# One weight pass for the second prompt tile and the sample tile, placed behind the sample tile's mLSTM

## The edit

Tile 1 no longer has a pass over `w_out` and `peer_wq` of its own: after its mLSTM the kernel goes to the sample attention at once, and after the sample mLSTM one pass serves tiles 1 and 2, with both routed chunk by chunk. Only tile 0's gathers can then run before that; they are spread anew (`U_PROJ`, `V_PAGES`, `HEAD_KINDS`, `V_OUT`, `PE_PLAN`). Products of 64 sample rows are split in two halves of 256 columns, written to partitions 0 to 63 and 64 to 127; the sample attention's score products are cut from a zero-padded 128 columns accumulated twice to two of 64. Tile 1's residual rows are no longer stored to HBM and read again.

```diff
-V_MID = [56, 128]
-PE_GROUPS = (18, 0, 18)
-PE_LATE, NDIAG = 8, 8
-PE_PLAN = (0, 2, 3, 3, 10)
+U_PROJ = 100
+HEAD_KINDS = ("p", "v", "p", "p")
+V_PAGES, V_OUT = (4, 2, 3), 16
+PE_GROUPS = (12, 24)
+PE_LATE, NDIAG = 12, 8
+PE_PLAN = (4, 4, 4, 12)
...
 def gather_order():
...
+    kinds = ["v"] * (DEC_B * sum(V_PAGES)) + list(HEAD_KINDS) * MH + ["v"] * V_OUT + ["p"] * PE_GROUPS[1]
+    rows = [(kind, 0, c) for c, kind in enumerate(kinds)]
+    order = [("u", 0, c) for c in range(COLS[0])] + rows[:-PE_LATE]
     end = len(order)
+    order += [o for c in range(PE_LATE) for o in (rows[c - PE_LATE], ("u", 1, c))]
+    order += [("u", 1, c) for c in range(PE_LATE, COLS[1])]
+    order += [("u", 2, c) for c in range(COLS[2])]
     order += [("v", t, c) for t in (1, 2) for c in range(COLS[t])]
...
 # w_in for tiles 1 and 2 (PE)
+                        if t and i < NFULL:
+                            for k in range(KS * s, KS * s + KS):
+                                for x in range(2):
+                                    last = nc.tensor.matmul(ps[64 * x:64 * x + 64, banks[1], 0:HC], XTS[:, k, :],
+                                                            RING[:, s, k - KS * s, HC * x:HC * x + HC], start=(k == 0), stop=(k == KT - 1))
...
 # sample attention (PE)
                 for hp in range(2):
-                    last = nc.tensor.matmul(ps[:, 6, :], QB[:, hp], KTG[:, hp], start=(hp == 0), stop=(hp == 1))
+                    last = nc.tensor.matmul(ps[half[hp], 6, :], QB[:, hp, half[hp]], KTG[:, hp], start=True, stop=True)
...
 # sample attention, DVE, in each of eight sequences
-                        take(8)
+                        take(V_PAGES[0])
...
-                        take(2)
+                        take(V_PAGES[1])
...
-                        take(6)
+                        take(V_PAGES[2])
...
 # w_out, then peer_wq for tiles 1 and 2 (PE)
+                for n in range(16):
+                    both_out_part(n // 4, n % 4)
...
+                for c in range(4):
...
+                    for s in range(NSLOT):
...
+                        for j in range(4):
+                            for k in range(KS):
+                                last = nc.tensor.matmul(ps[:, 4 + j // 2, 192 * (j % 2):192 * (j % 2) + 192], RING[:, s, k, j * P:j * P + P], HT[:, KS * s + k, :],
...
+                    row_step()
+                    both_scores(c)
+                    for x in range(PE_PLAN[c] - 1):
                         row_step()
...
 # routing of tiles 1 and 2 (DVE)
                 for c in range(4):
+                    for u in (1, 2):
+                        dve.wait_ge(a_sc, 4 + 2 * c + u)
...
+                        route_pair(u, c)
...
+                        if c >= 2:
+                            take(3)
```

More of the change, by code:

```diff
@@ L589, in _ @@
                     sp.dma_start(new_kv, kv).then_inc(st_kv, 16)
[L590 to L597, removed]
+                    sp.dma_start(s_rows[0].rearrange("b s a h d -> (b s) (a h d)"), kv[:, 0:1024]).then_inc(st_kv, 16)
                     def window(b):
@@ L663, in _ @@
                         sp.dma_start(Z[t][r, o:o + 512], ext[:, j:j + 8]).then_inc(ld_u, 16)
[L665 to L672, removed]
                 if t == 1:
+                    sp.wait_ge(ld_pt, 16)
+                    sp.wait_ge(z_done, 2)
+                    pages(0, slice(0, 768), pages_in, range(6, NPAGE))
                     for h in range(MH):
@@ new lines, in _ @@
+                if t == 0:
+                    for n in range(16):
+                        if n == 12:
+                            sp.wait_ge(v_y, 1)
+                            sp.dma_start(X, x_rows[0]).then_inc(ld_xr, 16)
+                            sp.dma_start(G2B[0], norm2_g.to_broadcast([P, D])).then_inc(ld_g2, 16)
+                        if n >= 4:
+                            sp.wait_ge(w_used, W_IN + n - 3)
+                        sp.dma_start(RING[:, n % 4], w_part(w_out, n % 4, Y_ORDER[n // 4])).then_inc(w_slot[n % 4], 16)
+                    for n in range(16):
+                        sp.wait_ge(w_used, W_IN + 16 + n - 3)
+                        sp.dma_start(RING[:, n % 4], w_part(peer_wq, n // 4, n % 4)).then_inc(w_slot[n % 4], 16)
+                    continue
@@ new lines, in _, with weights @@
+                sp.wait_ge(st_or, 48 * DEC_B + 48)
+                for n in range(3):
+                    sp.dma_start(OS[n][0:64], branch_out[n].rearrange("b q h d -> (b q) (h d)")).then_inc(ld_os, 16)
+                def weights(w, base, first, end):
+                    for n in range(first, end):
+                        if base + n >= 4:
+                            sp.wait_ge(w_used, WB + base + n - 3)
+                        sp.dma_start(RING[:, n % 4], w_part(w, n // 4, n % 4)).then_inc(w_slot[n % 4], 16)
@@ new lines, in memories @@
+                def memories(h):
+                    sp.wait_ge(v_c, MH + h + 1)
+                    sp.dma_start(s_C[0].rearrange("b h d e -> h d b e")[h], MC[h]).then_inc(st_c, 16)
+                weights(w_out, 0, 0, 1)
+                sp.dma_start(MC[3], state_mlstm_C[0].rearrange("b h d e -> h d b e")[3]).then_inc(ld_mc, 16)
+                weights(w_out, 0, 1, 4)
+                sp.wait_ge(t_y, 8)
+                sp.dma_start(X1[1], x_rows[1]).then_inc(ld_xr, 16)
+                sp.wait_ge(v_y, 3)
@@ new lines, in _ @@
+                sp.dma_start(X1[2][0:64], x_rows[2]).then_inc(ld_xr, 16)
+                weights(w_out, 0, 4, 7)
+                memories(0)
+                memories(1)
+                weights(w_out, 0, 7, 10)
+                memories(2)
+                memories(3)
+                weights(w_out, 0, 10, 13)
+                sp.wait_ge(v_no, 2)
+                sp.dma_start(s_n[0].rearrange("b h d -> (b h) d"), N32[0:32]).then_inc(st_out, 16)
+                for b in range(DEC_B):
+                    sp.dma_start(s_m[0, b:b + 1], MNEW[8 * b:8 * b + 1, 2]).then_inc(st_out, 16)
@@ new lines, in _ @@
+                weights(w_out, 0, 13, 16)
+                weights(peer_wq, 16, 0, 3)
+                sp.wait_ge(w_used, WB + 16)
+                sp.dma_start(G2B[1], norm2_g.to_broadcast([P, D])).then_inc(ld_g2, 16)
+                weights(peer_wq, 16, 3, 16)
+                sp.dma_start(s_win[0].rearrange("b w a h d -> b w (a h d)")[:, WIN - 8:WIN],
+                             new_kv.rearrange("(b s) n -> b s n", s=8)[:, :, 1024:1536]).then_inc(st_out, 16)
+            sp.wait_ge(t_sc, 12)
@@ new lines, in decay_spread, with state @@
+                def decay_spread():
+                    pe.wait_ge(v_decd, 4)
+                    nc.tensor.matmul(ps[:, 1, 0:32], ones[0:64], DECD[0:64].rearrange("p h b -> p (h b)"), start=True, stop=True).then_inc(t_decb, 1)
+                def state(h):
+                    n_c = MH * (t - 1) + h
+                    pe.wait_ge(v_kw, n_c + 1)
+                    if h:
+                        pe.wait_ge(v_c, n_c)
+                    if t == 1:
+                        for u in range(2):
+                            nc.tensor.matmul(ps[:, 2, 0:P], KW[:, u], Z[u][:, ZMV + h * P:ZMV + h * P + P], start=(u == 0), stop=(u == 1))
+                        for u in range(2):
+                            last = nc.tensor.matmul(ps[:, 2, P:P + 1], KW[:, u], ones[:, 0:1], start=(u == 0), stop=(u == 1))
+                    else:
+                        nc.tensor.matmul(m_state[:, 0:8], KW[0:64, 0], k_("batchmask")[0:64], start=True, stop=True)
+                        for j in range(2):
+                            last = nc.tensor.matmul(ps[:, m_memory + j, :], KW[0:64, 0], VB[0:64, 4 * j:4 * j + 4], start=True, stop=True)
+                    last.then_inc(t_c, 1)
@@ L983, in query_transposed @@
-                def query_transposed(c):
-                    pe.wait_ge(a_q2, c + 1)
-                    if c >= 2:
-                        pe.wait_ge(a_sc, 4 * t + c - 1)
-                    for j in range(4):
-                        last = nc.tensor.transpose(ps[:, 6 + c % 2, j * P:j * P + 64], QTOK[0:64, c % 2, j * P:j * P + P], ident[0:64, 0:64])
-                    last.then_inc(t_q2, 1)
-                if t == 2:
+                if t == 1:
+                    for h in range(MH):
+                        state(h)
+                    normalizers()
+                    continue
@@ new lines, in _, with x1_transposed, pair_scores @@
+                if t == 0:
+                    pe.wait_ge(v_y, 1)
+                    pe.wait_ge(v_hn, MH)
+                    for i in range(2, 4):
+                        y_transposed(i)
+                    def x1_transposed(c):
+                        pe.wait_ge(v_x1, c + 1)
+                        for q in range(4):
+                            k = 4 * c + q
+                            last = nc.tensor.transpose(ps[:, c, q * P:q * P + P], X[:, k * P:(k + 1) * P], ident)
+                        last.then_inc(t_h, 1)
+                    for n in range(8, 16):
```

(208 more changed lines are left out.)

526 lines of the change are left out of this document (216 added, 310 removed).

## The program it belongs to

```python
z = rmsnorm(x) @ w_in                       # 2048 x 6200
y = concat(conv(z), nsa(z, cache), mlstm(z, C, n, m))
x = x + y @ w_out                           # 2048 x 2048
h = rmsnorm(x)
q = h @ peer_wq                             # 2048 x 2048
s = q . subkeys                             # 8 heads x 2 x 128 scores
eidx, top = best 16 of 16 x 16 pairs        # 8 heads x 16 = 128 experts a row
g = softmax(top) * gelu(h . u[eidx])
x = x + sum over experts of g * v[eidx]     # u, v: 16384 x 2048 tables in HBM
y = rmsnorm_final(x)
```

## Baseline

| | |
|---|---|
| median of 3 runs | 2774.0 us (2772.99 to 2776.54) |
| time of the profiled execution | 2775.33 us |
| span of the profiled execution | 2773.4 us |
| DVE busy | 1943.4 us, 70% |
| PE busy | 1595.0 us, 58% |
| POOL busy | 1105.8 us, 40% |
| DMA | 990.95 MB, mean 357 GB/s |
| DMA queue of the gathers | 671.13 MB |
| queue of weights, cache pages and the rest | 317.29 MB |
| last indirect gathers and their use, 2150 us to the end | PE idle, DMA busy 99% |

### Profiler output for the unedited kernel

One profiled execution on the slowest core, in us unless ns is written; L12 is line 12 of the kernel. 1 busy time (PEld: TensorE's weight loads), 2 busy tenths in 40 slices (PEclk: granted clock), 3 DMA queues, 4 the chain that ended last, 5 costly groups with the idle time before them and its releaser, 6 DMA issues.

```text
span 2773.4 us, 19814 instructions
## 1 busy us (share of the span) xinstructions
PE 1595.0 (58%) x6033; PEld 904.8 (33%) x6033; DVE 1943.4 (70%) x2692; ACT 279.3 (10%) x622; POOL 1105.8 (40%) x644
## 2 busy tenths in 40 slices
PE   7997998768997756976676666455495000000000
PEld 3454662223444425655555555111132000000000
DVE  0123187765786575687777778786657999999998
ACT  0021120000111000111111111000010000000000
POOL 0000003222444142134333334123315888888885
PEclk9999999999998778988888888667798555555555
DMA  8986779998999799999999998879977999999997
GB/s 260 323 271 229 272 267 388 414 414 330 351 405 354 292 372 401 320 372 391 391 400 384 375 402 348 272 288 331 402 272 319 422 422 422 422 422 422 422 422 307
DMA packets 263310, 990.95 MB, mean 357 GB/s; under 512 B 31273, under 2 KB 56558, under 8 KB 179392
## 3 DMA queue, kind: packets, MB, share of 16 engines
q0 software_dynamic: 92160, 671.13, 59.6%
q1 hardware_dynamic: 165904, 317.29, 32.6%
q10 hardware_dynamic: 5168, 1.60, 0.2%
HBM read 978.63 MB, written 19.77 MB: 360 GB/s over the span
## 4 chain that ended last, share of the span: by engine, by line
PE 38%; DMA 21%; POOL 18%; DVE 11%; issue 5%; SPq 5%; ACT 1%; DVEq 0%; POOLq 0%
POOL arena L1880 18%; PE ps L789 15%; DMA arena<-in_peer_v_dram,arena 6%; DMA arena<-in_w_in_dram 6%; DMA arena<-in_cache_nsa_kv_dram 5%; PE ps L859 4%; PE ps L390 3%; DVE arena L1328 3%; PE ps L1025 2%; SPq L595 2%; PE ps L747 2%; PE ps L393 2%; SPq L596 2%; PE ps L1001 1%; PE ps L421 1%
## 5 line engine op out<-in xcount | busy, mean ns | idle before, releaser
L1880 POOL DMA_INDIRECT arena<-in_peer_u_dram,arena x320 | 512.1, 1600 | 1074.7 <-DVE arena L1325 634.0
L1325 DVE CUSTOM_DVE_ANT_0 arena<-arena 128x2048 bf16<-128x2048 f32 x320 | 733.3, 2292 | 171.3 <-DMA arena<-in_peer_u_dram,arena 167.0
L1880 POOL DMA_INDIRECT arena<-in_peer_v_dram,arena x320 | 593.5, 1855 | 562.9 <-DVE arena L1328 196.8
L1328 DVE SCALAR_TENSOR_TENSOR arena<-arena 128x2048 f32<-128x2048 f32 x260 | 611.3, 2351 | 90.0 <-DMA arena<-in_peer_v_dram,arena 52.0
L789 PE MATMUL ps<-arena 128*128 128x512 f32 (+3 forms) x1248 | 554.6, 598 | 72.9 <-DMA arena<-in_w_in_dram 53.9
L789 PEld LDWEIGHTS ps<-arena 128*128 128x128 f32 (+1 forms) x1248 | 210.6, 184 | 387.3 <-issue 364.2
L859 PE MATMUL ps<-arena 128*128 128x512 f32 (+1 forms) x384 | 196.8, 668 | 24.6 <-DMA arena<-in_w_out_dram 24.2
L747 PE MATMUL ps<-arena 128*128 128x512 f32 x288 | 135.3, 622 | 52.1 <-DMA arena<-in_peer_v_dram,arena 50.4
L390 PE MATMUL ps<-arena 128*128 128x128 f32 x512 | 76.5, 324 | 95.0 <-DMA arena<-in_cache_nsa_kv_dram 95.0
L1025 PEld LDWEIGHTS ps<-arena 128*128 128x128 f32 x1024 | 117.2, 193 | 3.8 <-issue 3.8
L1025 PE MATMUL ps<-arena 128*128 128x128 f32 x1024 | 117.6, 276 | 0.0
(11 more groups left out here) (338 smaller groups left out, 1563.9 us busy)
## 6 DMA issues: line engine op xcount, KB each, us to landing
arena<-in_w_in_dram SPq DMA_DIRECT2D x96, 1024.0 KB, 7.5
arena<-in_w_out_dram SPq DMA_DIRECT2D x48, 1024.0 KB, 7.0
arena<-in_peer_wq_dram SPq DMA_DIRECT2D x48, 1024.0 KB, 6.0
arena<-in_cache_nsa_kv_dram SPq DMA_DIRECT2D x128, 384.0 KB, 8.5
arena<-in_cache_nsa_kv_dram SPq DMA_DIRECT2D x128, 128.0 KB
arena<-in_state_win_kv_dram SPq DMA_DIRECT2D x32, 256.0 KB, 21.8
out_s_win_dram<-in_state_win_kv_dram SPq DMA_DIRECT2D x8, 1008.0 KB, 8.0
arena<-in_peer_u_dram,arena POOLq DMA_INDIRECT x320, 10.2
```

Source lines behind the costliest of these rows:

```text
L1325: nc.vector.tensor_tensor_reduce(out=PROD, in0=rows_in, in1=H[t], scale=1.0, scalar=0.0, op0=ALU.mult, op1=ALU.add, accum_out=DOTS[:, c:c ...
L1328: nc.vector.scalar_tensor_tensor(out=ACC[t], in0=rows_in, scalar=GG[:, t, c:c + 1], in1=ACC[t], op0=ALU.mult, op1=ALU.add).then_inc(g_used, 1)
L1880: nc.gpsimd.indirect_dma_start(BUF[SLOT[p]], None, tables[kind], bass.IndirectOffsetOnAxis(EIDX[:, t, c:c + 1].bitcast(U32), 0)).then_inc( ...
```

## Timing with the edit

The edit cost 0.99% of the run time.

| | before | after |
|---|---|---|
| median of 7 runs | 2773.0 us (2761.6 to 2776.5) | 2798.6 us (2790.4 to 2804.8) |
| span of the profiled execution | 2773.4 us | 2797.3 us |
| DMA | 990.95 MB, mean 357 GB/s | 954.81 MB, mean 341 GB/s |
| PE busy | 1595.0 us | 1431.7 us |
| DVE busy | 1943.4 us | 1929.9 us |

The ratio of after to before is 1.0099, 95% interval 1.0076 to 1.0123: slower by 1%, where 1.6% faster was forecast, and inside the forecast's range. The bytes did fall as the diff says. These are the page's DMA issues after, which answer to the earlier trace rows: a third of the weight pieces is gone.

What follows compares the result with a forecast made beforehand. It took DMA to bound the kernel where the change acts, with PE close behind in the projection and DVE in the last gathers. 280 + 25 - 55 - 180 - 115 = -45 us gave 2728 us, 8 times in 10 between 2655 and 2805.

Steps and rivals of the forecast that it cites:

- The end: Final stretch: tile 1's 128 u gathers at 2.6 us add 333 us, less 52 us for some 20 beside the routing: +280.
- That DMA bounds the kernel where the change acts: DMA share 0.92 in the projection, 0.99 in the sample attention and at the end; PE, then DVE, close behind.
- the stages behind the attention: After the sample attention: a wider pass with two tiles routed in it, put 25 us longer.
- The attention: Sample attention: 16 gathers a sequence fall to 9, saving 18 us each, 14 counted, over eight sequences: 115 us saved.
- a guess of 50 us for the chain: Sample attention: PE's own chain becomes the limit near 50 us a sequence, so 14 of 18 us count.
- Tile 1's stage: 883 to 1193 us: keeps its mLSTM, drops output, query and routing; 130 of 310 us stay, 180 saved.
- The projection: 28 of 128 takes leave, 73 us at 2.6; with PE busy 180 of 200 us, 55 us saved.
- The way to the other side that was named: Tile 0's gathers too few before late routing, attention at 62 us a sequence, routing 50 us longer: about 2840 us.
- further 50 us for routing both tiles on DVE: Part of the slower case: routing both tiles on DVE takes 50 us more than counted.

## Afterwards

### Why the prediction was wrong

The main cause of the measured outcome: tile 1's 128 `u` gathers can no longer run beside the sample attention, since their indices are known only after it. There a gather lengthened the kernel by 0.5 to 0.8 us (72 left out of the changed kernel's attention: 34 us less; 56 added to it: 45 us more); at the end, where nothing is left to hide under and DMA is at 0.99, it costs 2.45 us. The end, counted from 2150 us before and 1850 us after, grew by 324 us (132 more gathers), and the stages before it shrank by only 300 us. The move by itself, in the kernel before with its three weight passes kept, made it 260 us slower; by the difference of the two times the rest of the change won 233 us back. In bytes: DMA moves 36 MB less, 86 us at the 422 GB/s that the profile's page shows at the end, but the kernel is 24 us longer, so by this estimate about 110 us of unused DMA time were opened, in the attention (share 0.98 to 0.82) and behind it (0.85 to 0.74).

Point by point:

- That DMA bounds the kernel where the change acts: half right. It was full in the attention before, but full is not the same as binding. With no gather there at all the attention's own chain through PE, ACT and DVE still takes 58.1 us a sequence, or 54.8 us with the cut score products, where 67.1 us were measured with 16 gathers. The gathers filled a hole.
- The end, forecast +280 us (128 gathers less 20 that fit beside the routing, at 2.6 us), measured +324 us. The price was nearly right (2.45 us), and so was the allowance: 15 of tile 1's `u` gathers were issued before 1850 us. Not counted was the other side: by 2150 us the kernel before had issued 19 of the sample tile's `u` gathers, and none of those is issued before the end now, which makes 128 - 15 + 19 = 132. How much is the end's is a matter of the border: drawn behind the routing on DVE (2107 and 1847 us), the end grew by 284 us and the stages behind the attention by 52 us, in place of 324 and 12 us. Together they are +336 us by either border, where 280 + 25 = 305 us were forecast: 31 us too few. In these stages PE set the pace of the query product, busy for 134 of 134 us with 12 weighted sums standing between its chunks; with three quarters of the matmuls of the last 24 such sums left out the kernel took 35 us less.
- The attention, forecast -115 us, measured -65 us: the largest failed step. The forecast priced the seven gathers that leave each sequence at the DMA time of the end, 18 us, and cut that to 14 us by a guess of 50 us for the chain (8 x 14 is 112, not 115). The runs give 4 to 6 us for the seven gathers: 16 gathers lengthen a sequence by 9 us in the kernel before and nine by 5 us in the changed one, and in the changed one 16 take 66.0 us and nine 59.8 us. They give 54.8 us for the chain. The rest of the 7.4 us that a sequence won, 1 to 3 us, is put down to the cut score products (58.1 to 54.8 us, both without gathers), but that is read across two kernels that differ in more.
- Tile 1's stage, forecast -180 us, measured -186 us: this held.
- The projection, forecast -55 us, measured -70 us: the size was near, for a reason that isn't shown. The forecast counted the 28 gathers that leave; PE also got 77 us less busy there (422.9 to 346.0 us), with the sample tile's products split in halves, which it had not counted. Which of the two won the time was not run.
- Stages ahead of the projection took 8 us more, which was not forecast.
- The sum: +50 us from the attention, +31 us from the end and the stages behind the attention, and +9 us ahead of the projection and in the gaps, less 15 and 6 us from the projection and tile 1's stage, is 69 us, which is the way from -45 us to the 24 us that the two traces show.
- The way to the other side that was named, too few gathers for the DMA queues and an attention that stays at 62 us a sequence by PE and latency, is what happened, at 59.8 us. Its further 50 us for routing both tiles on DVE did not appear in that size: end and stages behind the attention together took 31 us more than forecast, and PE, not DVE, set the pace of the query product. The time was 2798.6 us rather than 2840 us.

At the end the profile's page shows 422 GB/s in slice after slice. The Trainium skill, "HBM Reference", section "Specifications (TRN2)", says that a core which streams alone measures about 425 GB/s, bounded by its 16 DMA engines; the trace agrees, with 422 GB/s. With DMA at that rate and its share at 0.99, a gather left for the end has no hole to go into there.

What stays open: the 35 us of the weighted sums on PE were shown by leaving sums out; moving those sums behind the routing instead was not tried, nor was another split of tile 0's gathers between the projection and the attention. That DMA and not DVE sets the 2.45 us at the end is read from the trace alone: DMA's share is 0.99, and DVE, at 2.3 to 2.4 us a gather, is busy in 888 of 947 us. How little a faster DMA alone would win there was not run.

### What to carry to other kernels

A transfer has no fixed price. Beside a stage that waits on its own chain it costs what it delays that chain (here 0.5 to 0.8 us, more as DMA fills up), and where nothing is left to hide it its whole DMA time (here 2.45 us), so a change that saves bytes but delays when transfers become possible must be summed with two prices. To learn the cheap price, leave the transfers out of the stage and look at what it still takes; a DMA share of 0.98 doesn't tell it. And before an end is said to have grown, see what the border between the stages does to the number.

### What was not expected of the hardware

Two halves of a 64-row product, side by side, take about half the time. In the projection the sample tile's products, as 256 columns to partitions 0 to 63 and 256 to partitions 64 to 127, run in the time of one of them: in the changed kernel's timeline of PE (start us, us, engine, line, operation, count) 16 such matmuls (line 820) take 1.95 us, beside 3.70 us for 8 of 512 columns (line 815).

```profile
675.93 3.70 PE L815 MATMUL ps<-arena 128*128 128x512 f32 x8
679.56 1.95 PE L820 MATMUL ps<-arena 128*64 128x256 f32 x16
```

That is about 1.6 us for each of 48 weight pieces, some 75 us of PE by this estimate; PE's busy time in the projection fell by 77 us. It can account for much of the 70 us that the projection won, but it was not run by itself, and 28 gathers left the projection too. The Trainium skill, "TensorE: Matmul & The Clock Gate", section "Part 3: Packing small matmuls — row/col tiling", says that small matmuls at different tile positions run concurrently in the array, and that the column of a position is where the output starts; it describes tiles of 32 and gives its measurements for those. The trace agrees for columns of 64, with 16 matmuls of 256 columns in little more than half the time of 8 of 512.

A page transfer whose number SP reads from a table was issued every 1.17 us (18.7 us for 16), and without the reading every 0.66 us (10.5 us for 16); the last page then took 21.2 us to land in place of 15.5 us, and only 1.7 us a sequence were won.
